# Four split weight buffers and nine raw slots instead of five and seven, and 74-row loads in two parts, in a decoder layer on eight cores

## The chip, the cores and the metric

The kernel runs on the eight cores of one Trainium2 chip, cores 0 to 3 on one die and 4 to 7 on the other. It is one launch. Its time is the device time of the slowest core, in microseconds (us). Each core has five engines with programs of their own: TensorE (PE, matmuls), VectorE (DVE), ScalarE (ACT), GpSimd (POOL) and SyncE (SP, here the one that issues the weight loads). They meet through semaphores alone.

## The reference

One layer of a decoder with four token mixers, for a prompt of 512 tokens and for 8 sequences of 4 sample tokens, all with the same float32 weights:

```python
def decoder_layer(x, mk, mv, ...):
    mix, ... = mix_block(rms_norm(x, norm_mix), w_in, w_s, b_s, w_pool, pool_scale, b_gate, mlstm_norm, w_dconv, w_out, ...)
    x = x + mix
    x = x + cross_attend(rms_norm(x, norm_cross), mk, mv, w_q, w_o)
    ffn, ffn_st = conv_ffn(rms_norm(x, norm_ffn), w_up, w_fconv, w_down, ffn_prefix)
    x = x + ffn
```

`mix_block` projects 2048 features to four groups: A gates inside chunks of 128 positions, B is a trailing mean, C is an mLSTM with a matrix state (its output is normalised by head and multiplied by `mlstm_norm`), D a short gated convolution. `cross_attend` reads keys and values of a memory of 256 rows, which is normalised and projected first (`mem_kv`). `conv_ffn` projects up to 2 x 5504 features, convolves over three tokens, gates and projects down. A last RMSNorm with `final_norm` gives y.

## The kernel before

Each core owns 64 rows of the prompt and works on NQ = 74 query columns (its rows with halo and its share of the sample tokens); keys and values are made for all T = 520 columns that it needs.

**Units.** All weights come as one list of 408 units of 128 x 1024 float32 (512 KB), in the order in which TensorE wants them. SyncE issues unit n into a raw slot of SBUF as soon as VectorE has finished with the unit that was in that slot before (`PREV[n]`). ScalarE copies the raw unit to `w_hi` in the fast float32 format (line 673), VectorE writes the remainder raw - w_hi to `w_lo` (line 1407), and TensorE takes three matmuls for each product, w_hi with x_hi, w_hi with x_lo, w_lo with x_hi. A unit on the query columns is six matmuls with 74 columns stationary and 512 moving (line 981 in projections, line 1363 in the down projection). Stages that make keys or values for all tokens are at line 963.

**Slots and buffers.** There are RAW slots of `w_raw` and as the layer goes on other tiles that are free by then join the ring of raw slots (`JOIN`): 28 in all in the feed-forward part. `w_hi` and `w_lo` have SP buffers, used in turn.

**The order.** Each engine's program is written out in full and split by the calls that move the weights on:

```python
act.wait_ge(landed[SLOT[n]], 16 * NTH[n])
if n >= SP:
    act.wait_ge(used, n - SP + 1)
...
def past(u):
    upto(u + SP)
```

`used` counts the units that TensorE has finished. `upto(last)` splits all units up to `last`; `past(u)` runs as far ahead of TensorE's unit u as the buffers allow, and other work stands between such calls. In the first phase, where the tokens arrive in 16 blocks of 128 features, `SPLIT_AT` says up to which unit is split at which block; unit 0 and unit 3 hold the gate weights (`gates(k)`, unit 0 for blocks 0 to 7), units 1, 2, 4 and on the value weights (`value_block`).

**Stages by unit.** Gates and the input projection 0 to 81 (mixer C's state work among them, B and A from 58 on), W_out from 82 with the memory's keys and values between and behind it up to 137, the queries' projection at 122, cross attention's W_o 138 to 145, feed-forward 146 to 407. The feed-forward part has 11 chunks: up 0, up 1, down 0, up 2 and so on. In each, ScalarE takes projections out (`up_evac`, `extend`), GpSimd does the convolution and writes `hid` (line 641), ScalarE copies it to `h_hi` (`hidden_high`, line 920).

**Loads by GpSimd** outside the list: the gain `n_bc` of mixer C (74 rows of 512), the token rows `x_tok` (74 x 2048) followed by the memory `m_raw` in four parts, and the last gain `fn_bc` (74 x 2048, line 619), issued between the convolutions of the last chunk.

Of the kernel before, what the change touches and what calls it, by code (L numbers as in the profile page):

```python
# [28 lines left out]
OWN = SEQ // NCORES  # L29
# [3 lines left out]
MT = NM // P  # L33
# [13 lines left out]
NQ = T - Q0  # L47
# [16 lines left out]
RAW, SP = 7, 5  # L64

U_GATE = [0, 3]
U_Q, U_DC, U_DX, U_DB, U_O, U_BX, U_AV, U_AU = 10, 20, 30, 40, 50, 58, 66, 74
# [38 lines left out]
SPLIT_AT = {0: 1, 3: 2, 8: 4, 15: 7}  # L106
# [14 lines left out]
U_TOK, U_GATED, U_SCALE, U_EARLY, U_VA = U_AV + 10, U_AV + 19, U_AV + 22, U_AU + 29, U_AU + 34  # L121
# [79 lines left out]
def build(nc, ins, outs):  # L201
    with ExitStack() as ctx:
        def sem(name):
            return ctx.enter_context(nc.semaphore(name))
# [85 lines left out]
        n_bc = late.take("n_bc", [NQ, GW])  # L290
# [29 lines left out]
        x_tok = big.take("x_tok", [NQ, D])  # L320
# [6 lines left out]
        rsm_c = big.take("rsm_c", [P, 4 * MT])  # L327
# [25 lines left out]
        fn_bc = at("fn_bc", R_VTOK, [NQ, D])  # L353
# [15 lines left out]
        ps = ctx.enter_context(nc.psum_tensor("ps", [P, 8, 512], F32))  # L369
# [8 lines left out]
        rsm_tr, rsm_cols, mk_ready, mv_ready = sem("rsm_tr"), sem("rsm_cols"), sem("mk_ready"), sem("mv_ready")  # L378
        rs_tr, rs_cols = sem("rs_tr"), sem("rs_cols")
# [8 lines left out]
        o_sig, nbc_in, yc_ready = sem("o_sig"), sem("nbc_in"), sem("yc_ready")  # L388
# [14 lines left out]
        ff_in, fn_in = sem("ff_in"), sem("fn_in")  # L403
# [5 lines left out]
        mem_in = [(nbc_in, 32), (wp_in, 32), (wm_in, 48), (pool_in, 32)]  # L409
# [41 lines left out]
        Y_NTH = {"D": 1, "C": 2, "B": 3, "A": 4}  # L451
        WINDOWS = [(P * t, P) for t in range(CH)] + [(VA0, P), (SMP, NT), (Q0, NQ), (VB0, NVB)]
# [67 lines left out]
        def _(pool):  # L520
# [45 lines left out]
            pool.dma_start(n_bc[:, :], ins["mlstm_norm"].partition_broadcast(NQ)).then_inc(nbc_in, 16)  # L566
# [15 lines left out]
            pool.dma_start(x_tok[:, :], ins["x_tok"]).then_inc(xt_in, 16)  # L582
# [32 lines left out]
            for c in range(NG):  # L615
                n = CHUNKS[c]
                if c == NG - 1:
                    pool.wait_ge(lo_ready, NORM_LAST + 1)
                    pool.dma_start(fn_bc[:, :], ins["final_norm"].partition_broadcast(NQ)).then_inc(fn_in, 16)
# [25 lines left out]
            pool.wait_ge(fn_in, 16)  # L645
# [308 lines left out]
        def _(pe):  # L954
# [326 lines left out]
            m.then_inc(rsm_tr, 1)  # L1281
            memory_keys(3)
            pe.wait_ge(rsm_cols, 1)
# [107 lines left out]
        def _(dve):  # L1391
# [209 lines left out]
            dve.wait_ge(nbc_in, 16)  # L1601
# [119 lines left out]
            dve.wait_ge(xt_in, 16)  # L1721
# [43 lines left out]
            dve.wait_ge(rsm_tr, 1)  # L1765
            copy(rsm_c[:, :], ps[:, 6, 0:4 * MT]).then_inc(rsm_cols, 1)
# [290 lines left out]
```

## Time and profile before

| | |
|---|---|
| three timed runs | 803.73 us median (790.65 to 804.36) |
| profiled execution | 792.56 us |
| its span on the slowest core, core 1 | 790.7 us |
| spans of all cores | 778.4 to 790.7 us |
| busy on core 1: PE, DVE, ACT, POOL | 95%, 81%, 67%, 34% |
| bytes moved, mean rate | 224.11 MB, 283 GB/s |

The span is from the first to the last instruction of a core; the execution's time lies 1.9 us above it. Busy shares are means over the whole span. All rows further below are from this one execution. In them PE, DVE, ACT, POOL and SP are the engines, PEld TensorE's weight load, and L673 the kernel's line 673.

### The profile page before, as it was taken

To read this page: it belongs to the slowest core of one execution; us is meant where nothing else is said; L and a number is where in the kernel's file an instruction comes from. 1 tells how busy PE (TensorE), PEld (TensorE's weight loads), DVE (VectorE), ACT (ScalarE), POOL (GpSimd) and SP (SyncE) were. 2 spreads that over 40 slices of the span, in tenths; PEclk is the share of its full clock that TensorE was granted. 3 is DMA by queue.
4 is the path that set the end of the run, shared out by engine and by line. 5 is a ranking of instruction groups with operands and counts; after the bars stand their busy time and mean duration, and the time that the engine had idled before them with its cause. 6 is when DMAs were issued, how large, how long until landed. Compare 5 with 4: busy or idle time off the path is not lost.

```text
span 790.7 us, 10408 instructions; the slowest of 8 cores (778.4 to 790.7 us)
## 1 busy us (share of the span) xinstructions
PE 751.6 (95%) x3861; PEld 530.9 (67%) x3861; DVE 638.3 (81%) x650; ACT 526.8 (67%) x650; POOL 272.6 (34%) x255
## 2 busy tenths in 40 slices
PE   3999999999999789999998999999999999999985
PEld 3998877886776447867655666666666666666743
DVE  3879766547577799674898999898989999999985
ACT  4936555435548777564796777777777888887964
POOL 1000000201001430100137847272626467595971
PEclk9999999999999899999999888888889999999997
DMA  8972877788999999999999999999999999999971
GB/s 247 325 235 76 222 223 182 217 234 190 295 278 309 327 328 276 315 310 294 304 333 321 325 337 316 338 316 334 328 328 331 326 329 326 331 323 311 330 242 28
DMA packets 62345, 224.11 MB, mean 283 GB/s; under 512 B 7563, under 2 KB 7641, under 8 KB 61760
## 3 DMA queue, kind: packets, MB, share of 16 engines
q1 hardware_dynamic: 59936, 216.91, 87.3%
q0 software_dynamic: 2208, 6.48, 2.9%
q8 instruction: 30, 0.49, 0.3%
q14 instruction: 19, 0.16, 0.1%
q10 hardware_dynamic: 152, 0.07, 0.0%
HBM read 221.95 MB, written 1.48 MB: 283 GB/s over the span
## 4 chain that ended last, share of the span: by engine, by line
PE 80%; DVE 8%; POOL 4%; DMA 3%; ACT 3%; issue 2%; SPq 0%; ACTq 0%; POOLq 0%; DVEq 0%
PE ps L981 47%; PE ps L1363 14%; PE ps L963 12%; DVE w_lo L1407 4%; PE ps L994 2%; DMA m_raw<-in_mem 2%; DMA x_raw<-in_x 1%; DVE m_lo L1708 1%; ACT w_hi L673 1%; PE ps L1005 1%; POOL cvf L635 1%; POOL cvf L631 1%; POOL tmp L634 1%; POOL tmp L632 1%; PE ps L1155 1%
## 5 line engine op out<-in xcount | busy, mean ns | idle before, releaser
L1407 DVE TENSOR_TENSOR w_lo<-w_raw,w_hi 128x1024 fp32r<-128x1024 f32 (+1 forms) x153 | 199.1, 1312 | 51.1 <-ACT w_hi L673 46.3
L673 ACT ACTIVATE w_hi<-w_raw 128x1024 fp32r<-128x1024 f32 (+2 forms) x155 | 160.7, 1045 | 97.5 <-PE ps L981 48.1
L981 PE MATMUL ps<-w_hi,c_hi 128*74 128x512 f32 (+1 forms) x368 | 148.7, 404 | 3.1 <-DVE w_lo L1407 3.1
L981 PE MATMUL ps<-w_hi,c_lo 128*74 128x512 f32 (+1 forms) x368 | 148.1, 402 | 0.0
L981 PE MATMUL ps<-w_lo,c_hi 128*74 128x512 f32 (+1 forms) x368 | 147.9, 402 | 0.0
L1407 DVE TENSOR_TENSOR w_lo<-more_raw,w_hi 128x1024 fp32r<-128x1024 f32 (+1 forms) x76 | 107.6, 1443 | 8.2 <-ACT w_hi L673 7.7
L673 ACT ACTIVATE w_hi<-more_raw 128x1024 fp32r<-128x1024 f32 (+1 forms) x76 | 79.1, 1047 | 21.3 <-PE ps L981 14.4
L981 PEld LDWEIGHTS ps<-w_hi,c_hi 128*74 128x74 f32 x368 | 55.1, 150 | 35.8 <-DVE w_lo L1407 4.2
L981 PEld LDWEIGHTS ps<-w_lo,c_hi 128*74 128x74 f32 x368 | 55.1, 150 | 32.0
L981 PEld LDWEIGHTS ps<-w_hi,c_lo 128*74 128x74 f32 x368 | 55.2, 150 | 30.4
L1363 PE MATMUL ps<-w_hi,h_hi 128*74 128x512 f32 x172 | 71.6, 416 | 3.9 <-DVE w_lo L1407 3.9
L1363 PE MATMUL ps<-w_hi,h_lo 128*74 128x512 f32 x172 | 71.1, 413 | 0.0
L1363 PE MATMUL ps<-w_lo,h_hi 128*74 128x512 f32 x172 | 70.9, 412 | 0.0
L628 POOL COPY st_out<-ext 128x8 f32<-128x8 f32 (+1 forms) x22 | 23.6, 1073 | 135.2 <-ACT ext L906 135.0
L981 PE MATMUL ps<-w_hi,a_hi 128*74 128x512 f32 (+4 forms) x144 | 58.1, 404 | 0.0
L981 PE MATMUL ps<-w_hi,a_lo 128*74 128x512 f32 (+4 forms) x144 | 56.6, 393 | 0.0
L981 PE MATMUL ps<-w_lo,a_hi 128*74 128x512 f32 (+4 forms) x144 | 56.5, 392 | 0.0
L963 PE MATMUL ps<-a_hi,w_hi 128*128 128x260 f32 x256 | 53.0, 289 | 1.3 <-DVE w_lo L1407 1.3
L963 PE MATMUL ps<-a_hi,w_lo 128*128 128x260 f32 x256 | 52.2, 286 | 0.0
L963 PE MATMUL ps<-a_lo,w_hi 128*128 128x260 f32 x256 | 52.1, 285 | 0.0
L963 PEld LDWEIGHTS ps<-a_hi,w_hi 128*128 128x128 f32 x256 | 40.4, 192 | 2.2 <-DVE w_lo L1407 1.6
L1363 PEld LDWEIGHTS ps<-w_hi,h_hi 128*74 128x74 f32 x172 | 26.3, 153 | 20.7 <-DVE w_lo L1407 5.1
(355 smaller groups left out, 1543.7 us busy)
## 6 DMA issues: line engine op xcount, KB each, us to landing
w_raw<-in_wall SPq DMA_DIRECT2D x149, 512.0 KB, 11.1
more_raw<-in_wall SPq DMA_DIRECT2D x72, 512.0 KB, 14.1
norm_raw<-in_wall SPq DMA_DIRECT2D x26, 512.0 KB, 13.9
row_raw<-in_wall SPq DMA_DIRECT2D x25, 512.0 KB, 14.0
mv_t<-in_wall SPq DMA_DIRECT2D x21, 512.0 KB, 11.1
mk_t<-in_wall SPq DMA_DIRECT2D x19, 512.0 KB, 11.1
y_raw<-in_wall SPq DMA_DIRECT2D x18, 512.0 KB, 13.9
early_b<-in_wall SPq DMA_DIRECT2D x13, 512.0 KB, 13.9
```

The costliest lines, as they stand in the source:

```text
L628: nc.gpsimd.tensor_copy(st_out[:, p, 0:n, 0:2], e[:, :, NPQ - 2:NPQ]).then_inc(st_done, 1)
L631: order(nc.gpsimd.tensor_tensor(o, e[:, :, 0:NQ - 2], tap(0), ALU.mult))
L632: order(nc.gpsimd.tensor_tensor(t, e[:, :, 1:NQ - 1], tap(1), ALU.mult))
L634: order(nc.gpsimd.tensor_tensor(t, e[:, :, 2:NQ], tap(2), ALU.mult))
L635: nc.gpsimd.tensor_tensor(o, o, t, ALU.add).then_inc(conv_done, 1)
L673: nc.scalar.activation(dst, src, ACT.Copy).then_inc(hi_ready, 1)
L963: m = nc.tensor.matmul(out, w, a[:, k, s:e], start=first and t == 0, stop=last and t == 2)
L981: m = nc.tensor.matmul(out, a[:, k, s:e], w, start=first and b == 0 and t == 0, stop=last and b == len(ks) - 1 and t == 2)
L994: return nc.tensor.transpose(dst, src, ident(n))
L1005: m = nc.tensor.matmul(ps[:, i, 0:TH], w_hi[:, u % SP, P * b:P * b + P], a[:, k, TH * i:TH * i + TH], start=k == 0 and a is a_hi, stop=k = ...
L1363: m = nc.tensor.matmul(ps[0:NQ, bank, :], a, w, start=c == 0 and k == 0 and t == 0, stop=c == NG - 1 and k == n - 1 and t == 2)
L1407: tt(w_lo[:, n % SP, 0:w], raw_of(n), w_hi[:, n % SP, 0:w], ALU.subtract).then_inc(lo_ready, 1)
```

## The change

SP goes from 5 to 4 and RAW from 7 to 9, which takes the same space (one `w_hi` and one `w_lo` buffer are as large as two raw slots). The feed-forward part then has 30 raw slots. The units at which further tiles join the ring move by one, and at block 15 units up to 6 are split instead of up to 7. The loads of `n_bc`, `x_tok` and `fn_bc` are issued as rows 0 to 63 and rows 64 to 73, and who waits for them waits for both. Two pairs of semaphores become one pair with higher counts. Lines behind the loads move down by 2 to 4, so line 673 is 677 in the changed kernel and line 1407 is 1411.

```diff
-RAW, SP = 7, 5
+RAW, SP = 9, 4
...
-SPLIT_AT = {0: 1, 3: 2, 8: 4, 15: 7}
+SPLIT_AT = {0: 1, 3: 2, 8: 4, 15: 6}
...
-U_TOK, U_GATED, U_SCALE, U_EARLY, U_VA = U_AV + 10, U_AV + 19, U_AV + 22, U_AU + 29, U_AU + 34
+U_TOK, U_GATED, U_SCALE, U_EARLY, U_VA = U_AV + 11, U_AV + 20, U_AV + 23, U_AU + 30, U_AU + 35
...
-        mem_in = [(nbc_in, 32), (wp_in, 32), (wm_in, 48), (pool_in, 32)]
+        mem_in = [(nbc_in, 48), (wp_in, 32), (wm_in, 48), (pool_in, 32)]
...
+        ROW_PARTS = [slice(0, OWN), slice(OWN, NQ)]
...
-            pool.dma_start(n_bc[:, :], ins["mlstm_norm"].partition_broadcast(NQ)).then_inc(nbc_in, 16)
+            for rows in ROW_PARTS:
+                pool.dma_start(n_bc[rows, :], ins["mlstm_norm"].partition_broadcast(rows.stop - rows.start)).then_inc(nbc_in, 16)
...
-            pool.dma_start(x_tok[:, :], ins["x_tok"]).then_inc(xt_in, 16)
+            for rows in ROW_PARTS:
+                pool.dma_start(x_tok[rows, :], ins["x_tok"][rows, :]).then_inc(xt_in, 16)
...
-                    pool.dma_start(fn_bc[:, :], ins["final_norm"].partition_broadcast(NQ)).then_inc(fn_in, 16)
+                    for rows in ROW_PARTS:
+                        pool.dma_start(fn_bc[rows, :], ins["final_norm"].partition_broadcast(rows.stop - rows.start)).then_inc(fn_in, 16)
...
-            pool.wait_ge(fn_in, 16)
+            pool.wait_ge(fn_in, 32)
...
-            m.then_inc(rsm_tr, 1)
+            m.then_inc(rs_tr, 1)
...
-            pe.wait_ge(rsm_cols, 1)
+            pe.wait_ge(rs_cols, 5)
...
-            dve.wait_ge(nbc_in, 16)
+            dve.wait_ge(nbc_in, 32)
...
-            dve.wait_ge(xt_in, 16)
+            dve.wait_ge(xt_in, 32)
```

What this does to the order of the engines is seen in listings of their instructions. In the first phase on ScalarE, around token block 8 (`a_hi` is the split of the tokens, `x_raw` on itself their square), before:

```order
L698 ACTIVATE a_hi<-x_raw,vec 128x520 [waits x_in3]
L673 ACTIVATE w_hi<-w_raw 128x8x64 [waits landed3]
L673 ACTIVATE w_hi<-w_raw 128x1024 [waits landed4]
L691 ACTIVATE x_raw<-x_raw 128x520 [waits act_lo]
L698 ACTIVATE a_hi<-x_raw,vec 128x520
```

and in the changed kernel:

```order
L702 ACTIVATE a_hi<-x_raw,vec 128x520 [waits x_in3]
L677 ACTIVATE w_hi<-w_raw 128x8x64 [waits landed3]
L677 ACTIVATE w_hi<-w_raw 128x1024 [waits used,landed4]
L695 ACTIVATE x_raw<-x_raw 128x520 [waits act_lo]
L702 ACTIVATE a_hi<-x_raw,vec 128x520
```

Nothing moved here, but the split of unit 4 now waits for `used`, that is for unit 0. In mixer C on ScalarE, before; unit 66 has raw slot 3 here and unit 67 raw slot 4, and `h_ss` are the squares of mixer C's `h_t`:

```order
L673 ACTIVATE w_hi<-w_raw 128x1024 [waits used,landed2]
L673 ACTIVATE w_hi<-w_raw 128x1024 [waits used,landed3]
L768 ACTIVATE u_t,h_ss<-h_t 74x128 [waits h_ready]
L768 ACTIVATE u_t,h_ss<-h_t 74x128 x3
L770 ACT_TABLE_LOAD
L770 ACTIVATE h_ss<-h_ss,cst 74x4 [waits h_sq]
L673 ACTIVATE w_hi<-w_raw 128x1024 [waits used,landed4,x_tr]
```

and in the changed kernel, where unit 65 is in slot 18 (`mv_t`) and unit 66 in slot 0:

```order
L677 ACTIVATE w_hi<-mk_t 128x1024 [waits used,landed17]
L677 ACTIVATE w_hi<-mv_t 128x1024 [waits used,landed18]
L772 ACTIVATE u_t,h_ss<-h_t 74x128 [waits h_ready]
L772 ACTIVATE u_t,h_ss<-h_t 74x128 x3
L774 ACT_TABLE_LOAD
L774 ACTIVATE h_ss<-h_ss,cst 74x4 [waits h_sq]
L677 ACTIVATE w_hi<-w_raw 128x1024 [waits used,landed0,x_tr]
```

The split of unit 66 moved from ahead of the block on `h_t` to behind it. At the end of the layer on ScalarE, before; the units are 399, 400, then the last `hidden_high`, then 401:

```order
L673 ACTIVATE w_hi<-early_b 128x1024 [waits used,landed24]
L673 ACTIVATE w_hi<-w_raw 128x1024 [waits used,landed0]
L920 ACTIVATE h_hi_173<-hid 128x3x72 [waits used,hid_ready]
L938 ACT_TABLE_LOAD
L938 ACTIVATE rsx<-cst 74x1
L673 ACTIVATE w_hi<-more_raw 128x1024 [waits used,landed7]
```

and in the changed kernel, where the units are 398, 399, then the last `hidden_high`, then 400:

```order
L677 ACTIVATE w_hi<-w_raw 128x1024 [waits used,landed1]
L677 ACTIVATE w_hi<-w_raw 128x1024 [waits used,landed2]
L924 ACTIVATE h_hi_173<-hid 128x3x72 [waits used,hid_ready]
L942 ACT_TABLE_LOAD
L942 ACTIVATE rsx<-cst 74x1
L677 ACTIVATE w_hi<-y_raw 128x1024 [waits used,landed21]
```

Unit 400 moved from ahead of the last `hidden_high` and the table load to behind them.

## Rows read from the trace of the kernel before

**Rows 1.** Spans and mean granted TensorE clock, all cores.

```profile
core 1: 790.7 us, clock 0.950
...
core 7: 785.3 us, clock 0.985
```

**Rows 2.** Busy by stretch, core 1: us, busy (count) of five engines, clock, DMA share, GB/s.

```profile
480.00:500.00 20.00, 20.00 (x80) 12.53 (x79) 18.39 (x13) 13.86 (x15) 10.50 (x10) 0.81 1.00 322
640.00:660.00 20.00, 20.00 (x91) 12.46 (x90) 19.76 (x16) 16.17 (x18) 10.22 (x10) 1.00 1.00 325
```

**Rows 3.** Chain of waits, core 1: start, us, what (x how many).

```profile
638.10 16.66 PE ps L981 x72
```

**Rows 4.** Waits of TensorE, core 1: us in total, times, longest.

```profile
PE ps L981 <- DVE w_lo L1407: 11.4, 8, 3.3
```

**Rows 5.** Waits of ScalarE for raw weights, core 1.

```profile
ACT w_hi L673 <- DMA w_raw<-in_wall: 2.3, 3, 1.0
```

**Rows 6.** The same wait on core 7.

```profile
ACT w_hi L673 <- DMA w_raw<-in_wall: 11.2, 20, 1.5
```

**Rows 7.** Timeline of the start, core 1: start, us, instruction [idle before <-releaser].

```profile
24.33 1.06 ACT L673 ACTIVATE w_hi<-w_raw 128x1024 fp32r<-128x1024 f32 x1 [0.36 <-DMA w_raw<-in_wall]
25.82 0.71 ACT L698 ACTIVATE a_hi<-x_raw,vec 128x520 fp32r<-128x520 f32 x1
26.97 0.71 ACT L698 ACTIVATE a_hi<-x_raw,vec 128x520 fp32r<-128x520 f32 x1
...
28.86 0.76 DVE L1416 SCALAR_TENSOR_TENSOR a_lo<-x_raw,vec,a_hi 128x520 fp32r<-128x520 f32 x1 [0.39 <-ACT a_hi L698]
...
29.54 2.32 DVE L1426 TENSOR_TENSOR x_raw<-x_raw 128x2080 f32<-128x2080 f32 x1
...
30.04 0.41 PE L1005 MATMUL ps<-a_lo,w_hi 128*128 128x260 f32 x2
...
32.20 0.40 PE L963 MATMUL ps<-a_hi,w_hi 128*128 128x260 f32 x2
...
36.51 0.41 PE L1005 MATMUL ps<-a_hi,w_hi 128*128 128x260 f32 x2
```

**Rows 8.** Timeline, first value transpose.

```profile
81.50 0.74 PE L994 MATMUL ps<-cst,z 128*128 128x128 f32 x5 [0.99 <-DVE v_smp L1477]
```

**Rows 9.** Timeline, mixer C.

```profile
211.67 0.40 PE L981 MATMUL ps<-w_hi,a_hi 128*128 128x512 f32 x1
...
211.94 2.36 DVE L1407 TENSOR_TENSOR w_lo<-w_raw,w_hi 128x1024 fp32r<-128x1024 f32 x2 [3.91 <-ACT w_hi L673]
```

**Rows 10.** Timeline, memory norm.

```profile
262.47 0.63 ACT L816 ACTIVATE sqm_tmp<-m_raw 128x512 f32<-128x512 f32 x1 [5.65 <-DMA m_raw<-in_mem]
...
295.60 0.36 PE L963 MATMUL ps<-m_hi,w_hi 128*128 128x256 f32 x1 [0.42 <-DVE w_lo L1407]
```

**Rows 11.** Timeline, GpSimd's load of the final norm's gain.

```profile
744.41 0.59 POOL L619 DMA_DIRECT2D fn_bc<-in_final_norm  x1
```

**Rows 12.** Timeline, cross attention's last weights.

```profile
401.46 0.46 PE L981 MATMUL ps<-w_hi,c_hi 128*74 128x512 f32 x1 [0.25 <-DVE w_lo L1407]
```

**Rows 13.** Timeline, first feed-forward chunk.

```profile
431.61 0.44 ACT L920 ACTIVATE h_hi<-hid 128x288 fp32r<-128x288 f32 x1 [5.15 <-POOL hid L641]
...
434.31 0.46 PE L981 MATMUL ps<-w_hi,c_hi 128*74 128x512 f32 x1 [2.66 <-DVE w_lo L1407]
```

**Rows 14.** Timeline, a chunk at full clock.

```profile
714.02 2.96 DVE L1407 TENSOR_TENSOR w_lo<-more_raw,w_hi 128x1024 fp32r<-128x1024 f32 x2
...
715.25 0.39 PE L981 MATMUL ps<-w_hi,c_hi 128*74 128x512 f32 x1
```

**Rows 15.** Timeline, the tail.

```profile
770.73 0.67 PE L1363 MATMUL ps<-w_hi,h_hi 128*74 128x512 f32 x1 [3.53 <-DVE w_lo L1407]
```

**Rows 16.** DMA issues: queue, count, KB each, us from issue to landing.

```profile
x_tok<-in_x_tok POOLq DMA_DIRECT2D x1, 592.0 KB, 9.9
```

**Rows 17.** Busy by stretch, core 1, behind the wait for the memory.

```profile
265.60:269.00 3.40, 2.84 (x7) 1.76 (x8) 3.40 (x5) 3.40 (x7) 2.18 (x2) 0.50 1.06 320
```

More of the change, by code:

```diff
@@ L377, in build @@
         ssq, root, rs_ready = sem("ssq"), sem("root"), sem("rs_ready")
-        rsm_tr, rsm_cols, mk_ready, mv_ready = sem("rsm_tr"), sem("rsm_cols"), sem("mk_ready"), sem("mv_ready")
+        mk_ready, mv_ready = sem("mk_ready"), sem("mv_ready")
         rs_tr, rs_cols = sem("rs_tr"), sem("rs_cols")
@@ L1764, in _ @@
             memory_key(2)
-            dve.wait_ge(rsm_tr, 1)
-            copy(rsm_c[:, :], ps[:, 6, 0:4 * MT]).then_inc(rsm_cols, 1)
+            dve.wait_ge(rs_tr, 2)
+            copy(rsm_c[:, :], ps[:, 6, 0:4 * MT]).then_inc(rs_cols, 1)
             memory_key(3)
```

## The prediction

> **What bounds the kernel now.** The first view is the span and granted TensorE clock of each core. The slowest core is core 1; core 7 is 5.4 us shorter at a higher clock [rows 1]. Second, the busy table by stretch shows where core 1 lost its clock: at 480 to 500 us TensorE is busy throughout at 0.81 of full speed, at 640 to 660 us throughout at 1.00 [rows 2]. So on core 1 the matmuls set the time. The chain of waits says the same in the feed-forward part: one piece is 72 matmuls in 16.66 us, which is 12 units of six, 1.39 us a unit [rows 3]. That is the price of everything below: **whenever TensorE runs out of split weights it loses time that nothing gives back.** The waits of TensorE are short and few: 11.4 us in eight waits for `w_lo` [rows 4]. Third, the waits of ScalarE for raw weights: 2.3 us on core 1 and 11.2 us (w_raw alone) on core 7 [rows 5, 6]. So a core with a full clock waits for transfers in places, core 1 hardly ever.
>
> **What the change does to the pipeline.** A unit passes raw slot, `w_hi` (ScalarE), `w_lo` (VectorE), TensorE. ScalarE may write unit n when TensorE has finished unit n - SP, and its program calls `past(u)`, that is `upto(u + SP)`. With SP = 4 instead of 5 all of ScalarE's and VectorE's other work stays tied to the same TensorE unit, and only the index of the weights that are split around it falls by one; the order listings show that. ScalarE's and VectorE's timetable stays as it is, but at each point of it one unit fewer stands ready. **TensorE's reserve falls from five units (6.9 us) to four (5.5 us).** In a steady stretch that costs nothing. Where ScalarE or VectorE is held for longer than the reserve, TensorE starves by one unit's time more: 1.38 us, or less where it did not wait yet. Raw slots rise by two, so 34 units stand fetched or split ahead of TensorE instead of 33.
>
> I went through the timeline of core 1 unit by unit and asked of each one whether TensorE would still have found its `w_lo` ready had that come as late as the next unit's. The places where it would not:
>
> *Start, +2.2.* `SPLIT_AT[8]` stays 4, so at token block 8 ScalarE must split unit 4. Before, buffer 4 was free: the split starts at 24.33 and lasts 1.06 [rows 7]. Now unit 4 takes the buffer of unit 0, which TensorE holds until its gate matmuls of block 7 end (30.04 + 0.41 = 30.45). All `a_hi` of later blocks stand behind that wait on ScalarE. `w_hi` ends at 31.5, `w_lo` (1.2 to 1.3 us) at 32.85, and TensorE wants it at 32.20: +0.65. From there `a_hi` comes every 1.15 us (25.82, 26.97), as fast as TensorE's 1.2 us a block, but VectorE's sum of squares, 2.32 us, which ran at 29.54 under that reserve, now starts after `a_lo` of block 11 at about 35.8 and ends at 38.1; `a_lo` of block 12 takes 0.76 more, 38.8, and TensorE, which wanted it at 36.51, now with its 0.65 at 37.2: +1.6. Sum 2.2. Bounds: 0.7 if the sum of squares finds a gap, 3.0 if `a_hi` falls behind as well (another 0.8 us).
>
> *First value transpose, -0.6.* TensorE waits 0.99 for `v_smp` [rows 8], behind splits on VectorE of which one is no longer asked for there. Bounds 0 and -0.99.
>
> *Unit 66, +1.55.* In mixer C ScalarE now does the squares of `h_t` and the table load ahead of unit 66 instead of behind it (order listing). The first `w_lo` after that block starts at 211.94 and takes half of 2.36, so it ends at 213.1 to 213.2; TensorE starts unit 66 at 211.67 [rows 9]. Bounds 1.2 and 1.6.
>
> *Memory norm, +1.38 and +0.3.* ScalarE waits 5.65 us for `m_raw`, and TensorE then lives off single `w_lo`s up to a wait of 0.42 at 295.60 [rows 10]. TensorE starves there already, so one unit less in reserve is one unit's time: +1.38. The 0.3 is the second part of the `x_tok` load: one more DMA issue on GpSimd in front of `m_raw`. Such an issue takes 0.59 us [rows 11]; TensorE's wait falls due only if `m_raw` lands later. Bounds 0 and 0.59.
>
> *Units 142 to 157, +1.38.* Small waits end this stretch, 0.25 at 401.46 [rows 12]; it is already without slack.
>
> *Unit 174, +1.38.* ScalarE waits 5.15 us for GpSimd's `hid` and TensorE 2.66 us for the `w_lo` behind it [rows 13]. One unit less in hand: 4.0 us.
>
> *Chunks at full clock, +2.0.* In four chunks VectorE is the engine that is just fast enough. From 714.02 the two `w_lo` of units 362 and 363 take 2.96 us; the first is ready at about 715.9, while TensorE has started unit 361 at 715.25, under the end of the matmul before it [rows 14]. Shifted by one unit, 361 would come that late: 0.44 us. The same count gives 0.29, 0.23 and 0.43 at units 287, 313 and 337, 1.4 in all, and each stop costs some 0.15 of restart. Bounds 0.7 and 3.0. While the clock is 0.81 a unit takes 1.57 us and nothing is late.
>
> *Tail, +1.38 and +0.6.* ScalarE does the last `hidden_high` and a table load before unit 400 instead of before 401 (order listing). TensorE restarts at 770.73 after a wait of 3.53 [rows 15]; it will restart with eight units to do instead of seven. GpSimd works without a gap from 734 until it releases that `hid`, and the second `fn_bc` issue, 0.59 [rows 11], stands in that chain: +0.6. Bounds for the latter 0 and 0.6.
>
> *Raw slots, 0 on core 1* (it waits 2.3 us for them in all [rows 5], in the opening, before there is anything to fetch ahead); one unit, 512 KB at 325 GB/s [rows 2], 1.6 us, on a core that is bound by transfers at the end. Semaphores that share a name cost nothing.
>
> *Loads in two parts.* `x_tok` moved 592 KB in 9.9 us [rows 16], 61 GB/s, against 325 GB/s for all of a core's traffic [rows 2]; no wait on it stands in the chain, so a faster landing is worth nothing and only the issue counts. By the Trainium skill, "DMA: Bandwidth & Descriptors", under "Why a DMA increments its semaphore by 16 and not by 1", a transfer is spread over the largest number up to 16 that divides both slowest dimensions: two engines for 74 rows, sixteen for 64. Two of 16 engines would be 2/16 of 325, 41 GB/s and 14.6 us; the trace's 61 GB/s disagrees and fits the exception that the same section makes for some direct copies. The same page, "Rules for kernel authors", says of two transfers to disjoint parts of the partitions: "Don't bother". The sum would be the same by either.
>
> Sum: 2.2 - 0.6 + 1.55 + 1.38 + 0.3 + 1.38 + 1.38 + 2.0 + 1.38 + 0.6 = **+11.6 us**. Each term adds, because TensorE is busy between the places and the next place has a full reserve again. The profiled execution took 792.56 us (span 790.7); with the sum **804.2 us**, 1.5% more; I say 804.5 for a little of restart after each new stop. The three timed runs are 790.65, 803.73 and 804.36, so the profile is of the faster kind; from the median the same sum would give 815.
>
> **Rivals.**
> *The clock falls as well (slower, over 2%).* At 265.60 to 269.00, when TensorE resumed after its wait for `m_raw`, it was granted 0.50, the lower of its two levels, for 3.4 us [rows 17], which costs 1.7 us. The new or longer waits at 37, 212 and 434 us could each bring such a stretch: 3 times 1.7 is 5.1, 809.3 us (+2.1%). It decides from the third such stretch on. For it: the wait at 434 grows from 2.66 to 4.0. Against it: the wait of 2.66 there is followed by matmuls of 0.39 to 0.46 us, the first one alone slow [rows 13], and the two others are under 2 us. Chance 0.22.
>
> *Another core ends last.* If the stretch at 0.81 does not fall on cores 0 and 1, core 7 (785.3, [rows 1]) is last. It has the terms up to the feed-forward part, 2.2 - 0.6 + 1.55 + 1.38 + 0.3 + 1.38 + 1.38 = 7.6, less 1.6 for the raw slots, plus 1.38 and 0.6 at the tail: 793.3 span, 795 us. Chance 0.13.
>
> *The parts speed up the loads.* The rule on row counts would do this here: `x_tok` lands sooner, `m_raw` behind it too, and up to 3.3 us [rows 4] of the wait at the memory norm come back: 801 us. The rule is the one cited under the loads. Against it, 61 GB/s. Chance 0.05.
>
> *The reserve is not what is lost.* Nothing says that VectorE and ScalarE run at the same pace when one buffer is gone; if the splits catch up in every place, only the GpSimd issues are left: 791 to 794 us, no change. For it: most of the 408 units never wait. Against it: the waits at 434 and 771 follow from the order of ScalarE's program, not from pace. Chance 0.10. With it goes 0.02 that the raw slots bring over 2% because transfers hold core 1 in a way that its 2.3 us hide.
>
> **How the numbers follow.** The forecast has 0.48. Its own range, from the bounds above, is 0.7 - 1.0 + 1.2 + 1.38 + 0 + 1.0 + 1.38 + 0.7 + 1.38 + 0 = 6.7 to 3.0 + 0 + 1.6 + 1.38 + 0.6 + 1.38 + 1.38 + 3.0 + 1.38 + 0.6 = 14.3 us: 799 to 807. To hold 8 in 10 the range must take in the rival with core 7 and that of the clock, and some of the runs that lie as the median does: 792 to 818. A change of this kernel under 2% can hardly be told from none. Over 2% slower is the clock rival and the upper end of the forecast, 0.27; faster by over 2%, 0.03; the rest, 0.70.
>
> **What would show it.** In the profile after: `w_hi` of unit 4 at 30.5 instead of 24.33, and a wait of TensorE near 37 to 39; a wait for `w_lo` of about 1.5 near 214; the waits of 2.66 and 3.53 us grown to about 4.0 and with eight units behind the last; new waits of 0.3 to 0.6 in full-clock chunks; the same matmul durations at equal clock. Wrong if the waits of TensorE for `w_lo` do not rise from 11.4 by about 8 us, or if the wait of ScalarE for raw weights falls on the core that ends last.

## Result and the profile after

The changed kernel is slower: its time is **1.0067 times** that of the kernel before, with a 95% interval of 1.0045 to 1.0088. In four of the seven timed runs of the kernel before and in one of the changed kernel's seven, one die ran at a lower clock; without these the runs took 788.4 to 790.7 us before and 792.8 to 797.2 after, while the medians over all runs, 803.06 before and 795.12 after, point the other way. The profiled execution took 792.56 us before and 794.41 after (span 792.5).

The cores of the profile after, to be read beside [rows 1]:

```profile
core 1: 791.2 us, clock 0.988
core 2: 792.5 us, clock 0.983
...
core 5: 787.5 us, clock 0.994
...
core 7: 789.5 us, clock 0.990
```

The stretch at 0.81 that held cores 0 and 1 back before does not occur. No core is held back by its clock alone, and the slowest, core 2, is 5.0 us above core 5. Core 2's clock by stretch:

```profile
374.00:388.00 14.00, 13.16 (x55) 9.87 (x53) 2.75 (x7) 3.39 (x7) 0.54 (x1) 0.64 0.90 306
640.00:660.00 20.00, 19.86 (x89) 12.02 (x88) 19.52 (x16) 16.18 (x19) 9.42 (x9) 1.00 0.99 329
```

From 374 to 388 us it was granted 0.64 on average: two stretches at the lower level of its clock, 1.2 GHz, with one at the full level between them. From 640 to 660 us TensorE works at full clock. The same view has 1.00 for core 5 from 374 to 388. The waits of core 2, as in [rows 4, 5]: engine, line, what was waited for, us in total, times, longest.

```profile
PE ps L985 <- DVE w_lo L1411: 17.3, 20, 2.4
...
ACT w_hi L677 <- DMA w_raw<-in_wall: 7.6, 11, 1.9
```

TensorE waits 17.3 us for `w_lo` in 20 waits, and ScalarE waits 7.6 us for raw weights, both more than core 1 before. On core 2 itself the kernel before has 14.2 and 11.4 us of the same waits, so on one and the same core the first grew by 3.1 us only. Now the places, on core 2. The start, as in [rows 7]:

```profile
29.90 1.06 ACT L677 ACTIVATE w_hi<-w_raw 128x1024 fp32r<-128x1024 f32 x1 [6.12 <-PE ps L1009]
31.00 1.23 DVE L1411 TENSOR_TENSOR w_lo<-w_raw,w_hi 128x1024 fp32r<-128x1024 f32 x1 [6.34 <-ACT w_hi L677]
...
32.28 0.51 PE L967 MATMUL ps<-a_hi,w_hi 128*128 128x260 f32 x2 [0.56 <-DVE w_lo L1411]
...
35.12 2.32 DVE L1430 TENSOR_TENSOR x_raw<-x_raw 128x2080 f32<-128x2080 f32 x1
...
38.17 0.51 PE L1009 MATMUL ps<-a_hi,w_hi 128*128 128x260 f32 x2 [1.32 <-DVE a_lo L1420]
```

ScalarE stood for 6.12 us until unit 0 was free, `w_lo` of unit 4 came 0.56 late, and the sum of squares ran at 35.12 in front of the token split of block 12, for which TensorE waited 1.32. The middle of the layer, as in [rows 8 to 10]:

```profile
83.17 0.74 PE L998 MATMUL ps<-cst,z 128*128 128x128 f32 x5 [1.00 <-DVE v_smp L1481]
...
214.98 0.47 PE L985 MATMUL ps<-w_hi,a_hi 128*128 128x512 f32 x1 [1.49 <-DVE w_lo L1411]
...
262.33 2.36 DVE L1411 TENSOR_TENSOR w_lo<-row_raw,w_hi 128x1024 fp32r<-128x1024 f32 x2 [2.81 <-DMA x_tok<-in_x_tok]
...
263.61 0.46 PE L985 MATMUL ps<-w_hi,y_hi 128*74 128x512 f32 x1 [1.79 <-DVE w_lo L1411]
...
264.96 0.63 ACT L820 ACTIVATE sqm_tmp<-m_raw 128x512 f32<-128x512 f32 x1 [4.75 <-DMA m_raw<-in_mem]
```

The wait for `v_smp` is what it was, 1.00. At unit 66 there is a new one, 1.49. At 262.33 VectorE stands for `x_tok` with splits queued behind it, and TensorE waits 1.79 for unit 89. ScalarE's wait for `m_raw` is 4.75 here; over the eight cores it is 4.8 to 5.9 us, against 4.5 to 5.7 before, so it has not changed. The end of the layer, where [rows 15] had a wait for the last `hidden_high`:

```profile
749.39 1.06 ACT L677 ACTIVATE w_hi<-row_raw 128x1024 fp32r<-128x1024 f32 x1 [3.66 <-DMA row_raw<-in_wall]
...
751.76 0.45 PE L1367 MATMUL ps<-w_hi,h_hi 128*74 128x512 f32 x1 [2.92 <-DVE w_lo L1411]
```

On this core ScalarE waits 3.66 us for a transfer and TensorE 2.92 behind it.

To see what each stage cost over all cores, I took the end of TensorE's work on single units, as the median of the eight cores, in the profiles before and after. A difference that grows between two units arose there. The last step holds a drop of the clock on half of the cores as well, as told further below.

| TensorE done with unit | before | after | difference | step |
|---|---|---|---|---|
| 4 | 41.5 | 43.6 | +2.1 | +2.1 |
| 65 | 211.8 | 213.9 | +2.1 | 0.0 |
| 70 | 226.4 | 230.2 | +3.8 | +1.7 |
| 88 | 258.4 | 262.2 | +3.8 | 0.0 |
| 108 | 302.9 | 307.9 | +5.0 | +1.2 |
| 137 | 371.9 | 377.5 | +5.6 | +0.6 |
| 173 | 429.4 | 438.9 | +9.5 | +3.9 |

From here on the kernel before has two cores at 0.81, so the durations of stretches are the better measure, again as medians of the eight cores: the units 174 to 199 take 40.8 us before and after, 100 units from 200 on take 142.7 us before and 142.6 after, the 70 units from 300 on 101.1 and 100.1, the last 38 units 58.1 and 58.4. That the 100 units take the same time does not mean that nothing changed in them: two effects of 2 us cancel there, as the experiments and the part on why the prediction was right or wrong show.

### The profile page after: what moved, and what is told of

It reads as the page before. It is cut to its first block, busy times and chain, and to the rows that moved or that the text cites. A ratio compares the mean times of both kernels' runs of the same rounds, so it can differ in the third digit from the quotient of the medians.

```text
span 792.5 us, 10412 instructions; the slowest of 8 cores (786.8 to 792.5 us)
## 1 busy us (share of the span) xinstructions
PE 744.1 (94%) x3861; PEld 518.2 (65%) x3861; DVE 636.6 (80%) x650; ACT 528.5 (67%) x650; POOL 264.2 (33%) x258
## 4 chain that ended last, share of the span: by engine, by line
PE 52%; DVE 32%; DMA 8%; ACT 5%; issue 2%; SPq 0%; POOL 0%; ACTq 0%; DVEq 0%
PE ps L985 29%; DVE w_lo L1411 28%; PE ps L967 13%; PE ps L1367 4%; ACT w_hi L677 3%; DMA w_raw<-in_wall 3%; DMA y_raw<-in_wall 3%; PE ps L998 2%; DMA x_raw<-in_x 1%; DVE m_lo L1712 1%; DMA x_tok<-in_x_tok 1%; PE ps L1009 1%; PE ps L1328 1%; PE ps L1159 1%; DVE x_tok L1679 0%
## 5 line engine op out<-in xcount | busy, mean ns | idle before, releaser
L1411 DVE TENSOR_TENSOR w_lo<-w_raw,w_hi 128x1024 fp32r<-128x1024 f32 (+1 forms) x174 | 227.3, 1324 | 60.4 <-ACT w_hi L677 57.7
L677 ACT ACTIVATE w_hi<-w_raw 128x1024 fp32r<-128x1024 f32 (+2 forms) x176 | 183.2, 1047 | 109.4 <-PE ps L985 56.0
L985 PE MATMUL ps<-w_hi,c_hi 128*74 128x512 f32 (+1 forms) x368 | 146.0, 397 | 6.5 <-DVE w_lo L1411 4.9
L985 PE MATMUL ps<-w_hi,c_lo 128*74 128x512 f32 (+1 forms) x368 | 143.5, 390 | 0.0
L985 PE MATMUL ps<-w_lo,c_hi 128*74 128x512 f32 (+1 forms) x368 | 143.5, 390 | 0.0
L1411 DVE TENSOR_TENSOR w_lo<-more_raw,w_hi 128x1024 fp32r<-128x1024 f32 (+1 forms) x72 | 99.4, 1411 | 3.0 <-ACT w_hi L677 2.8
L677 ACT ACTIVATE w_hi<-more_raw 128x1024 fp32r<-128x1024 f32 (+1 forms) x72 | 75.4, 1048 | 17.7 <-PE ps L985 10.0
L1367 PE MATMUL ps<-w_hi,h_hi 128*74 128x512 f32 x172 | 69.1, 402 | 4.2 <-DVE w_lo L1411 4.1
L632 POOL COPY st_out<-ext 128x8 f32<-128x8 f32 (+1 forms) x22 | 18.1, 823 | 138.3 <-ACT ext L910 138.3
L967 PEld LDWEIGHTS ps<-a_lo,w_hi 128*128 128x128 f32 x256 | 39.9, 191 | 0.0
```

The source lines that it names most:

```text
L632: nc.gpsimd.tensor_copy(st_out[:, p, 0:n, 0:2], e[:, :, NPQ - 2:NPQ]).then_inc(st_done, 1)
L677: nc.scalar.activation(dst, src, ACT.Copy).then_inc(hi_ready, 1)
L967: m = nc.tensor.matmul(out, w, a[:, k, s:e], start=first and t == 0, stop=last and t == 2)
L985: m = nc.tensor.matmul(out, a[:, k, s:e], w, start=first and b == 0 and t == 0, stop=last and b == len(ks) - 1 and t == 2)
L1367: m = nc.tensor.matmul(ps[0:NQ, bank, :], a, w, start=c == 0 and k == 0 and t == 0, stop=c == NG - 1 and k == n - 1 and t == 2)
L1411: tt(w_lo[:, n % SP, 0:w], raw_of(n), w_hi[:, n % SP, 0:w], ALU.subtract).then_inc(lo_ready, 1)
```

## Experiments

Each kernel's time is compared with that of the kernel before on the same chip; the number is the ratio, with its 95% interval, and the median time. Three chips were used, and on them the kernel before takes about 785 us. Where a diff changes `RAW` or `SP`, the last entry of `SPLIT_AT` and the units at which tiles join the ring move with it, and are not shown again. Positions of units are again medians over the cores of the profiled execution.

**Loads in two parts alone.** RAW and SP are as before.

```diff
-RAW, SP = 9, 4
+RAW, SP = 7, 5
...
-SPLIT_AT = {0: 1, 3: 2, 8: 4, 15: 6}
+SPLIT_AT = {0: 1, 3: 2, 8: 4, 15: 7}
...
```

> The kernel before with the three 74-row loads in two parts each and the shared semaphore pair, RAW and SP as before (7 and 5). Theory 1 (the lost split buffer is the cost): no change beyond the extra GpSimd issues, 0 to +0.9 us, ratio 1.000 to 1.001; the wait of ScalarE for the memory stays at 5.2 to 5.7 us. Rival A (the two parts land sooner): the wait for x_tok and the memory shrinks and the time falls by up to 3 us, ratio 0.996. Rival B (the two parts are the cost of the change): ratio near 1.006, as the changed kernel.

Measured: 0.9991 (0.9960 to 1.0022), 786.89 us. The parts cost nothing that can be measured, so rival B falls. The whole 3 us of rival A would be the edge of the interval, but its mechanism is not there: ScalarE's wait for `m_raw` is 4.8 to 7.3 us over the eight cores, against 4.5 to 5.7 before. The theory's band of 5.2 to 5.7 was too narrow for that wait, too.

**The changed kernel with whole loads.**

```diff
-        ROW_PARTS = [slice(0, OWN), slice(OWN, NQ)]
+        ROW_PARTS = [slice(0, NQ)]
...
```

(The counts that are waited for go back with it.)

> The changed kernel with each 74-row load whole again; RAW 9 and SP 4 stay. Theory 1: the loads carry next to nothing, so the ratio to the kernel before stays between 1.005 and 1.008, and TensorE still waits at units 66, 89, 91 and 174. Rival B: the ratio falls to 1.00.

Measured: 1.0081 (1.0070 to 1.0092), 792.35 us. So the loss is that of the step from 5 to 4 split buffers and from 7 to 9 raw slots. TensorE's units 4, 70 and 108 end at 43.4, 229.9 and 307.8, as in the changed kernel.

**Four split buffers and seven raw slots.**

```diff
-RAW, SP = 9, 4
+RAW, SP = 7, 4
```

> The changed kernel with 7 raw slots instead of 9, SP 4 (buffers alone; the units at which tiles join the ring move down by two). If transfers bind the last 70 units and the order of slots sets where that stretch starts, two units fewer ahead cost 2 x 1.6 = 3.2 us: 798 us, ratio 1.010 to 1.011, and the units up to 180 end when they do in the changed kernel. If the raw slots are worth nothing: ratio 1.006 to 1.007 as in the changed kernel.

Measured: 1.0108 (1.0066 to 1.0150), 794.75 us, against 1.0081 with nine slots on the same chip. The one with nine slots has whole loads, which cost nothing either way. The intervals overlap, so a gain of 0.3%, or about 2 us, from two raw slots has the expected sign and is less than the expected 3.2 us, but the times do not show it. Nor do the profiles: when ScalarE takes up unit 360, the raw weights have been there for 4.3 us with nine slots on this chip and for 1.7 us with seven, but for only 0.1 us in the profile of the changed kernel itself, on another chip (medians over the cores). So the difference between two executions is as large as that between seven slots and nine.

**The step the other way: six split buffers and five raw slots.**

```diff
-RAW, SP = 7, 5
+RAW, SP = 5, 6
```

> The kernel before with the step taken the other way: SP 6 and RAW 5, loads whole. Theory 1: TensorE's stalls behind the memory norm, in units 142 to 157 and at unit 175 shrink by up to one unit's 1.38 us each, some -3 us at unit 180, against +1.6 us for one unit less fetched ahead: 788 to 790 us, ratio 0.997 to 0.999. Rival (raw slots are what matters, a split buffer more is worth nothing): +1.6 us or more, ratio 1.002 or above.

Measured: 1.0043 (1.0015 to 1.0070), 788.88 us. This miss taught most. Up to unit 180 the theory held in its sign: TensorE is there at 441.5, against 443.4 with five buffers on the same chip, 1.9 us earlier where some 3 were expected. But its 100 units from 200 on took 150.2 us instead of 142.6. The table by stretch for core 4, with five buffers in the first experiment (columns as in [rows 2]):

```profile
480.00:620.00 140.00, 139.14 (x623) 85.73 (x622) 136.65 (x104) 113.20 (x125) 95.59 (x73) 1.00 1.00 329
```

and with six:

```profile
480.00:620.00 140.00, 134.65 (x590) 79.82 (x589) 123.10 (x100) 107.06 (x120) 91.79 (x66) 1.00 1.00 330
```

TensorE and VectorE were busy less, not more. The timeline with six buffers shows what happened:

```profile
571.68 1.21 DVE L1407 TENSOR_TENSOR w_lo<-row_raw,w_hi 128x1024 fp32r<-128x1024 f32 x1
...
572.39 9.63 POOL L628 COPY st_out<-ext 128x8 f32<-128x8 f32 x1 [11.18 <-ACT ext L906]
...
577.35 2.34 DVE L1407 TENSOR_TENSOR w_lo<-norm_raw,w_hi 128x1024 fp32r<-128x1024 f32 x2
...
579.62 2.34 DVE L1407 TENSOR_TENSOR w_lo<-more_raw,w_hi 128x1024 fp32r<-128x1024 f32 x2
...
581.97 0.18 POOL L629 COPY st_out<-ext 128x8 f32<-128x8 f32 x1
...
582.00 1.23 DVE L1407 TENSOR_TENSOR w_lo<-mk_t,w_hi 128x1024 fp32r<-128x1024 f32 x1
```

GpSimd's copy of 128 x 8 elements, the first instruction of its convolution, was in the engine for 9.63 us from 572.39 on, while VectorE ran split after split, 1.21 us each, with no gap between them. It ended when VectorE's next split, at 582.00, no longer followed without a gap. That is no single case: in the profiles of the kernel before, of the first experiment and of this one, all 135 such copies that took over 2 us ended 0.05 to 0.06 us after the end of a VectorE instruction, and VectorE had no gap before that. ScalarE then waited for the convolution, here in the stretch of the table, 480 to 620 us:

```profile
ACT cvf L913 <- POOL cvf L635: 19.6, 4, 5.7
```

and TensorE for ScalarE and VectorE: compared with the same kernel with a pause of VectorE (below), its first stop in each chunk, at units 212, 236, 260 and 284, costs 0.8 to 1.9 us, and three units behind each 0.35 us. Over the whole kernel the copy's mean is seen in the groups by line (busy us, mean ns, then idle before it), all on core 4. Five buffers, the first experiment:

```profile
L632 POOL COPY st_out<-ext 128x8 f32<-128x8 f32 (+1 forms) x22 | 33.8, 1536 | 107.6 <-ACT ext L910 107.3
```

Four buffers, the changed kernel:

```profile
L632 POOL COPY st_out<-ext 128x8 f32<-128x8 f32 (+1 forms) x22 | 16.8, 762 | 130.8 <-ACT ext L910 130.8
```

Six buffers:

```profile
L628 POOL COPY st_out<-ext 128x8 f32<-128x8 f32 (+1 forms) x22 | 87.3, 3967 | 102.1 <-ACT ext L906 101.4
```

So the copy's mean is 3967, 1536 and 762 ns with six, five and four split buffers. Why is not shown. It is not how often VectorE waits for ScalarE: between 440 and 700 us it stands for over 0.03 us in front of a `w_lo` 14 to 16 times on a core with six buffers, 15 to 19 times with five (the first experiment) and 14 to 21 times with four. Where these stops fall must then make the difference, which is inferred.

The kernel before pays for the same hold. In the chunk behind 467 us the copy on its core 3, the instruction of VectorE with which it ends, and what came of it:

```profile
467.14 5.53 POOL L628 COPY st_out<-ext 128x8 f32<-128x8 f32 x1 [8.46 <-ACT ext L906]
...
472.60 1.23 DVE L1407 TENSOR_TENSOR w_lo<-w_raw,w_hi 128x1024 fp32r<-128x1024 f32 x1
...
481.52 0.45 ACT L913 ACTIVATE cvf<-cvf 128x288 f32<-128x288 f32 x1 [3.13 <-POOL cvf L635]
...
484.64 0.45 PE L981 MATMUL ps<-w_hi,c_hi 128*74 128x512 f32 x1 [0.53 <-DVE w_lo L1407]
```

Cores 3 to 6 have this copy of 5.5 us and take 8.9 to 9.0 us for the five units 211 to 215. Core 7, where the copy took 0.95, takes 6.95 for them and 140.7 us for the 100 units, while cores 2 to 6 take 142.6 to 142.7. Core 2, with copies of 4.0 and 4.2 us, loses its time at other units. So the hold costs the kernel before 2.0 us on cores 2 to 6, and the changed kernel has none of it: not one of its copies takes over 2 us.

**The start.** The table entry of the changed kernel that makes ScalarE split unit 4 at block 8 is moved.

```diff
-SPLIT_AT = {0: 1, 3: 2, 8: 4, 15: 6}
+SPLIT_AT = {0: 1, 3: 2, 8: 3, 11: 4, 15: 6}
```

> The changed kernel with one table entry different: unit 4 is split at token block 11 instead of 8 (unit 3 stays at block 8), so that ScalarE's splits of the tokens of blocks 9 to 11 no longer stand behind the wait for unit 0, and VectorE makes w_lo of unit 4 ahead of its sum of squares. Theory (the start's +2.2 us are 0.65 of waiting for unit 4 and 1.6 of the token split behind the sum of squares): 1.6 us come back at unit 4, and stay to the end: 0.2% less than the changed kernel, ratio to the kernel before 1.004 to 1.006 on a chip where the changed kernel has 1.007. Rival (the start is hidden by transfers later on): unit 4 is earlier, the end is not.

Measured: 1.0071 (1.0036 to 1.0107), 789.32 us. TensorE ends unit 4 at 42.2 instead of 43.6 and unit 88 at 260.8 instead of 262.2, so 1.4 of the expected 1.6 us came back there. The ratio is above the expected 1.004 to 1.006, but does not resolve the matter, since its interval is wider than the effect.

**VectorE's wait for the token rows, in the kernel before.**

```diff
-            dve.wait_ge(xt_in, 16)
             past(U_OUT[0] + 4)
+            dve.wait_ge(xt_in, 16)
```

> The kernel before with VectorE's wait for the token rows moved behind two splits that stood ready in the queue behind it (units 90 and 91). Theory: TensorE's stop at unit 90 of 0.3 to 1 us goes, and the larger one at unit 92, which ends with the memory's transfer, shrinks little: 0 to 1 us at unit 108, ratio 0.999 to 1.000. Rival (the wait is the bound of that stretch): 2 us or more.

Measured: 1.0003 (0.9974 to 1.0031), 785.04 us. TensorE ends unit 108 at 302.6, against 302.8 with the same split buffers in the first experiment. The moved wait takes 0.3 us out of unit 90, and the larger stop behind it, unit 92 with 5.4 to 5.5 us, stays. So the wait is not what bounds that stretch; the stop that is left is the one for `m_raw`.

**Six split buffers with a pause of VectorE.** This tests whether VectorE's gapless work holds the copy. The diff is on the kernel with six split buffers and five raw slots.

```diff
                 if what == "up" and c:
                     upto(U_UP[c] + (15 if c == NG - 1 else 7) + SP)
                     hidden_low(c - 1)
+                if what == "up" and c not in (1, NG - 1):
+                    upto(U_UP[c] + 11 + SP)
+                    dve.wait_ge(st_done, 4 * c + 1)
```

> Six split buffers and five raw slots, and in nine chunks of the feed-forward part VectorE waits, once its share of splits is done, until GpSimd has made its first small copy. Theory (VectorE without a gap between splits holds up GpSimd's 128 x 8 copy, 9.6 us in one chunk with six split buffers against 0.2 for a free one, and the convolution, ScalarE and TensorE behind it): the mean of that copy falls from 4.0 us to under 1, TensorE's 100 units from 200 to 299 take 142 to 143 us instead of 150, and the ratio falls from 1.004 to 0.995 to 0.999. Rival (the copy waits for something else, such as transfers or ScalarE): the copy stays at 4 us or VectorE waits with it, and the time stays or grows.

Measured: 0.9973 (0.9953 to 0.9993), 782.61 us, the only kernel of this study that came out faster than the kernel before by more than its interval. The wait alone took it from 1.0043, on another chip, to there. Part of the 0.27% may be the clock's: in 9 of the 32 executions of the kernel before behind this ratio, and in 3 of the 12 of this kernel, two cores have a mean clock near 0.95, as cores 0 and 1 in [rows 1], and without those the medians are 783.6 and 782.4 us, a ratio of 0.998. The copy on core 4:

```profile
L628 POOL COPY st_out<-ext 128x8 f32<-128x8 f32 (+1 forms) x22 | 35.2, 1600 | 98.4 <-ACT ext L906 97.9
```

and the stretch of the same core:

```profile
480.00:620.00 140.00, 140.00 (x631) 87.26 (x630) 139.65 (x105) 113.12 (x126) 107.30 (x73) 1.00 1.00 331
```

The copy fell from 3967 to 1600 ns, not to under 1000 as expected. The copies that still take over 2 us, 47 of 176, each end 0.05 to 0.06 us after a VectorE instruction behind which there is a gap. TensorE's 100 units take 140.7 us instead of 150.2, two less than with five buffers.

**The pause and the moved wait with five split buffers, then the pause alone.**

> The kernel before (five split buffers, seven raw slots) with both of the former edits: VectorE's wait for the token rows moved, and the wait for GpSimd's first copy. Theory: the copy falls from 1.4 to under 0.8 us, which frees GpSimd in the first chunk (unit 175's stop of 2.6 us shrinks by up to 1 us), with up to 1 us at the memory norm: ratio 0.997 to 0.999. Rival (transfers set the end of the last 70 units and swallow it): 1.000.

Measured: 0.9980 (0.9958 to 1.0002), 783.19 us; the interval just reaches 1. The second kernel has the pause alone, with the diff above on the kernel before:

> The kernel before with VectorE's wait for GpSimd's first copy alone. Theory: GpSimd's copy falls from a mean of 1.4 to about 1.1, the units 200 to 299 from 142.6 to 140.7 us as in the kernel that also moved the wait for the token rows, and since the end is bound by transfers little of it is left: ratio 0.997 to 0.999. Rival (the moved wait for the token rows carried that gain): 1.000.

Measured: 1.0000 (0.9980 to 1.0019), 785.96 us. Both have 140.7 us for the 100 units on every core, some 2 us less than most cores take without the pause, and as much as core 7 of the kernel before. Both also stand for transfers later: the last 38 units take 58.3 and 59.0 us. With five buffers the pause gives nothing that can be measured at the end.

**Six split buffers, the pause, and the moved wait.**

> Six split buffers, five raw slots, the wait for GpSimd's first copy, and VectorE's wait for the token rows moved as well. Theory: with six buffers the token rows' wait holds up nothing any more, so no change to the kernel with the first edit alone: ratio 0.996 to 0.998. Rival: it adds up to 1 us, ratio 0.995 to 0.996.

Measured: 0.9999 (0.9978 to 1.0019), 785.28 us, outside what either theory expected. TensorE's 100 units take 140.7 us here too, and it ends unit 299 at 609.9 against 608.6 with the pause alone. The moved wait should be worth nothing or a little, so this near twin, on a third chip, puts a limit on the 0.9973 above: that six buffers and the pause beat the kernel before is not settled. That the pause takes six buffers from 1.0043 down to 1.00 or less is seen in both.

**The pause in the changed kernel.** The diff is that of the pause above.

> The changed kernel (four split buffers, nine raw slots, loads in two parts) with VectorE's wait for GpSimd's first copy in nine chunks. Theory (with four buffers VectorE stops between splits by itself, and the copy takes 0.76 to 0.79 us already): nothing to gain, ratio as the changed kernel's, 1.006 to 1.009, TensorE's units 200 to 299 in 142.6 us or up to 2 us less. Rival (the wait helps by something else than the copy): a gain as large as with six buffers, over 0.5%.

Measured: 1.0081 (1.0051 to 1.0111), 792.89 us; the copy's mean stays at 794 ns and the 100 units at 142.6 us. With four buffers no copy is held for long, and nothing is won. Beside the kernel before with the same pause (140.7 us) this is also the cleanest measure of the lost buffer in these 100 units: some 2 us, in four places, units 216 and 217, 241, 264 and 265, and 289.

**The pause three units earlier, with six buffers.**

```diff
-                    upto(U_UP[c] + 11 + SP)
+                    upto(U_UP[c] + 8 + SP)
```

> Six split buffers and five raw slots with VectorE's wait three units earlier in its program (it was three splits behind ScalarE there, and GpSimd's copy still took 3.4 us of these). Theory: the copy's mean falls from 1.6 to under 1 us and GpSimd ends each chunk some 2 us earlier; TensorE does not wait for GpSimd there, so the time stays: ratio 0.996 to 0.999. Rival (VectorE's stop is long enough to starve TensorE): units 200 to 299 above 142 us, ratio above 1.000.

Measured: 1.0011 (0.9986 to 1.0035), 786.55 us. The copy's mean:

```profile
L628 POOL COPY st_out<-ext 128x8 f32<-128x8 f32 (+1 forms) x22 | 10.7, 486 | 116.7 <-ACT ext L906 116.7
```

It falls to 486 ns and no copy takes over 2 us, so the hold is gone, but the 100 units take 142.7 us: TensorE now loses some 2 us at the same four places as with four buffers, behind VectorE's earlier stop. The copy was shortened by a wait on VectorE in both kernels and nothing else was changed, and each long copy ends with a VectorE instruction. That VectorE's gapless stretch is what holds GpSimd's copy is thereby shown; by which path it does so is not.

## Why the prediction was right or wrong

The range and the sign held; the forecast did not. It said 804.5 us and +1.5%; the measured ratio means +0.7%, or about 5 us on the kernel before. The time of 794 to 795 us is that of the rival in which another core ends last, and another core did. That the number fits as well as it does is partly luck: the rival's core 7 ends at 789.5 us, not 793.3, and the last one, core 2, is one of four cores with a drop of the clock between 374 and 388 us that the rival does not have.

- **The core that sets the end** is the step that failed first. The sum was made on core 1, with its 159 us at 0.81, as if that stretch belonged to the kernel. In the profile after, no core has it. The prediction had named a sign of this: that ScalarE's wait for raw weights falls on the core that ends last. Core 2 has 7.6 us of it, against 2.3 on core 1 before. Its other sign, TensorE's waits for `w_lo` up from 11.4 by about 8 us, came short as well: they are 17.3. The rival's own sum up to unit 174 is 7.6 us, on a core without that stretch; the terms below make 7.3, but with misses of either sign among them.
- **Start, +2.2**: +2.1 in the medians, in the two places named (waits of 0.56 and 1.32 in the timeline of core 2). Right, and confirmed by the table entry, which gave 1.4 back at unit 4.
- **Value transpose, -0.6**: wrong. The wait is 1.00. VectorE's one split fewer did not bring `v_smp` forward.
- **Unit 66, +1.55**: +1.7. Right.
- **Memory norm, +1.38 and +0.3**: +1.2 up to unit 108. Right in size. The 0.3 for a second issue is nil: unit 108 ends at 302.8 with the loads in parts and five buffers, as before, and at 307.8 with whole loads and four. VectorE's wait for `x_tok` stands in TensorE's way more than it did, at unit 89, which takes 3.9 us where unit 90 took 1.7 before. One place was missed: unit 112, behind VectorE's work on the memory's keys, takes 2.0 us instead of 1.4, +0.6.
- **Units 142 to 157, +1.38**: 24.2 us before and 25.6 after, +1.4. Right. The step of 3.9 in the table has more in it. On cores without a drop of the clock, units 138 to 173 take 57.2 us before and 59.2 after, and 0.6 of this 2.0 lies at units 172 and 173, so that it belongs to the next place.
- **The clock, as its rival had it**: on cores 0 to 3 after, units 138 to 173 take 62.3 to 62.4 us. Of that, 3.2 us are the lower clock level, between 374 and 388 us, behind the end of the memory's values, where the rival had not named a place. It is in every kernel here on some cores: two of eight before had some 10 us at the lower level there, four of eight after, but seven of eight with five buffers and the pause and the moved wait. So it isn't shown to be an effect of the change, and it is one reason why single cores differ by up to 5 us. Of the three places that the rival did name, two saw nothing. At the third, the wait before unit 174, cores 0, 2, 3 and 4 have a stretch of 3.4 us at the lower level somewhere between 440 and 447 us; in the kernel before, cores 2 and 7 have one there too. The units 172 to 175 take 10.1 to 10.6 us with it and 9.0 without it.
- **Unit 174, +1.38**: wrong in size. Units 172 to 175 take 8.7 us before and 9.0 after, +0.3, on cores without a drop of the clock. The reason lies in what the experiments found. Before, on core 3 (timeline, columns as in [rows 7]):

```profile
406.81 4.00 POOL L628 COPY st_out<-ext 128x8 f32<-128x8 f32 x1 [11.76 <-ACT ext L906]
...
428.75 0.81 POOL L641 TENSOR_TENSOR hid<-cvf,cvf 128x288 f32<-128x288 f32 x1
...
429.60 0.44 ACT L920 ACTIVATE h_hi<-hid 128x288 fp32r<-128x288 f32 x1 [5.16 <-POOL hid L641]
...
432.30 0.46 PE L981 MATMUL ps<-w_hi,c_hi 128*74 128x512 f32 x1 [2.67 <-DVE w_lo L1407]
```

and after, on core 5:

```profile
413.94 0.87 POOL L632 COPY st_out<-ext 128x8 f32<-128x8 f32 x1 [13.16 <-ACT ext L910]
...
434.79 0.81 POOL L645 TENSOR_TENSOR hid<-cvf,cvf 128x288 f32<-128x288 f32 x1
...
435.63 0.44 ACT L924 ACTIVATE h_hi<-hid 128x288 fp32r<-128x288 f32 x1 [4.40 <-POOL hid L645]
...
438.34 0.45 PE L985 MATMUL ps<-w_hi,c_hi 128*74 128x512 f32 x1 [2.38 <-DVE w_lo L1411]
```

The first copy took 4.00 us before and 0.87 after, the way from its start to `hid` 21.9 and 20.9 us, and TensorE's wait is 2.67 and 2.38 instead of the 4.0 predicted. So the shorter copy goes with the shorter way; why only 1.1 of its 3.1 us arrive at `hid`, and why the copy was let through sooner at this place, is not shown. The sum had treated ScalarE's and VectorE's timetable as fixed and GpSimd as untouched.
- **Chunks at full clock, +2.0**: right, and hidden. Of the units that the prediction names, 313 and 337 take 1.75 us instead of 1.40 on all cores that had no stop there before, 361 does on seven of eight, and the first stop is at 289 and not 287. Three more chunks, in which core 1's clock was low, have the same stops. A stop shows in the unit's time and hardly in the waits: at unit 241 on core 5 the first matmul starts 0.53 us after the one before instead of 0.23, and only 0.14 us of that is idle. In the 100 units from 200 on this costs some 2 us (142.6 against 140.7, both with the pause). The 100 units still take what they took before, because in the kernel before most cores lost 2.0 us there to the held copy, which four buffers let through. The prediction has nothing of this gain.
- **Tail, +1.38 and +0.6**: +0.3 for the last 38 units. The stop did move from unit 401 to unit 400, with eight units behind it, but did not grow: the two units take 4.6 us before and 4.4 after (medians). What sets the pace there is transfers: on core 2 the wait of 2.92 stands behind one. The term was priced on a core that transfers hardly touched, and it is there where they leave room: in the experiment with whole loads, where the raw weights lie ready some 1 to 4 us ahead from unit 360 on, the two units take 6.8 us against 4.7 in the first experiment, on the same chip.
- **Raw slots, -1.6 on cores bound by transfers**: not shown, neither by the times (1.0108 against 1.0081 for two slots) nor by the profiles.
- **Loads in two parts**: nothing, as said. `x_tok` whole landed in 9.9 us; of its parts, that of 64 rows landed in 9.1 us and that of 10 rows in 9.7. By the Trainium skill, "DMA: Bandwidth & Descriptors", under "Why a DMA increments its semaphore by 16 and not by 1", 74 rows would go over two engines and 64 over sixteen, unless the exception that it makes for some direct copies holds. The landing times, nearly the same for all three, agree with the exception and not with the rule.

The mechanism of the forecast, that each place where ScalarE or VectorE is held costs TensorE up to one unit's time once the reserve is one unit smaller, is shown at four places and in the chunks. The four are worth 2.1 + 1.7 + 1.2 + 1.4 = 6.4 us; with unit 112 and unit 174 they make 7.3, and the chunks' 2 us up to unit 299 are balanced by the copy. The ratio leaves 5.3 (0.0067 x 790) here, and 6.4 (0.0081 x 785.6) with whole loads on another chip. What does not come through disappears at the end: on that other chip TensorE gets to the end of unit 369 at 722.4 us with four buffers and 712.9 with five, and then needs 55.4 us for the last 38 units instead of 58.5. There the later core waits less for transfers. How much of that the raw slots bring is not resolved.

## What to carry to other kernels

A buffer taken from a software pipeline costs up to one tile's time at each place where a producer is held for longer than the reserve, and nothing elsewhere; count those places from the timeline with the index shifted by one. Count them on a core whose clock was not throttled, and then ask of each term whether it lies ahead of the stretch in which transfers set the pace or in it. An engine that is given more room to run without pause can take it from a neighbour: look at how long the other engine's smallest instruction takes. And a stage whose time did not change can hold two effects that cancel; compare it unit by unit, and core by core, before you call a term zero.

## What the runs showed of the hardware

GpSimd's copy of 128 x 8 elements takes 0.18 to 0.19 us when it is let through, and was held for 9.63 us while VectorE ran eight `w_lo` subtractions of 128 x 1024 back to back at 1.21 us; it ended when the next one no longer followed without a gap. In the kernel before, between 440 and 700 us, a `w_lo` beside GpSimd's products and sums took 1.7 us (median) instead of 1.21. With the granted clock at its lower level for two stretches between 374 and 388 us, a core lost 3.2 us up to unit 173; cores 0 to 3 of the changed kernel, which have these stretches, end at 789.1 to 792.5 us and cores 4 to 7 at 786.8 to 789.5. And two cores of one die can run at 0.81 for 159 us, as in the kernel before, while the two others of the die run at 1.00 (core 3 from 480 to 500 us).
